# Turned rows evicted by two engines, a regrouped routing chain and one early gate quarter in a hybrid attention and mixture-of-experts layer

**Profile.** One profiled execution on the slowest core, in us unless ns is written; L12 is line 12 of the kernel. 1 busy time (PEld: TensorE's weight loads), 2 busy tenths in 40 slices (PEclk: granted clock), 3 DMA queues, 4 the chain that ended last, 5 costly groups with the idle time before them and its releaser, 6 DMA issues.

```text
span 1545.3 us, 16783 instructions
## 1 busy us (share of the span) xinstructions
PE 1481.5 (96%) x6612; PEld 997.6 (65%) x6612; DVE 679.2 (44%) x932; ACT 507.2 (33%) x691; POOL 53.9 (3%) x62
## 2 busy tenths in 40 slices
PE   7999999999999999999999999899998999999893
PEld 6887788888777888888888886533433433343331
DVE  5546665467656555454545655610112021211226
ACT  4444444455544444434444434300200200020011
POOL 0000000043300000000000000000000000000000
PEclk9999999999999999999999999999999999999996
DMA  9554555544444555555555965099999999999993
GB/s 304 186 170 161 165 179 196 171 162 161 139 137 136 175 180 190 191 191 192 194 193 182 384 223 168 32 410 420 388 416 418 394 419 418 419 393 417 420 400 128
DMA packets 132205, 394.88 MB, mean 256 GB/s; under 512 B 13216, under 2 KB 15904, under 8 KB 107552
## 3 DMA queue, kind: packets, MB, share of 16 engines
q1 hardware_dynamic: 123264, 384.46, 67.2%
q10 hardware_dynamic: 8864, 9.37, 1.8%
HBM read 391.71 MB, written 2.10 MB: 255 GB/s over the span
## 4 chain that ended last, share of the span: by engine, by line
PE 61%; issue 37%; DVE 1%; DMA 1%; ACT 0%; SPq 0%; ACTq 0%; POOLq 0%; DVEq 0%; POOL 0%
PE bank L470 18%; PE bank L471 18%; PE bank L475 18%; PE bank L765 1%; PE bank L497 1%; PE bank L628 1%; PE bank L650 1%; DMA w_ring<-in_w_in_dram 1%; PE bank L562 1%; PE bank L641 0%; PE bank L677 0%; PE bank L676 0%; DVE res L2117 0%; DVE res L2123 0%; PE bank L735 0%
## 5 line engine op out<-in xcount | busy, mean ns | idle before, releaser
L1463 DVE TENSOR_TENSOR w_lo<-w_ring,w_hi 128x1024 fp32r<-128x1024 f32 (+1 forms) x312 | 381.9, 1226 | 307.3 <-ACT w_hi L1057 306.4
L1057 ACT ACTIVATE w_hi<-w_ring 128x1024 fp32r<-128x1024 f32 (+1 forms) x312 | 327.2, 1050 | 317.5 <-PE bank L475 313.8
L470 PE MATMUL bank<-w_hi,xT_hi 128*128 128x512 f32 (+1 forms) x864 | 346.5, 401 | 4.0 <-ACT w_hi L1057 4.0
L471 PE MATMUL bank<-w_hi,xT_lo 128*128 128x512 f32 (+1 forms) x864 | 334.9, 388 | 0.0
L894 PE MATMUL bank<-moe_ring,xg 128*64 128x512 f32 x1024 | 227.5, 595 | 14.4 <-DMA moe_ring<-in_w_up_dram 8.5
L475 PE MATMUL bank<-w_lo,xT_hi 128*128 128x512 f32 (+1 forms) x864 | 229.3, 387 | 0.0
L470 PEld LDWEIGHTS bank<-w_hi,xT_hi 128*128 128x128 f32 x864 | 162.3, 188 | 40.7 <-issue 7.6
L471 PEld LDWEIGHTS bank<-w_hi,xT_lo 128*128 128x128 f32 x864 | 162.5, 188 | 32.4 <-issue 1.9
L475 PEld LDWEIGHTS bank<-w_lo,xT_hi 128*128 128x128 f32 x864 | 161.6, 188 | 33.3
L894 PEld LDWEIGHTS bank<-moe_ring,xg 128*64 128x64 f32 x1024 | 73.8, 137 | 162.1 <-issue 160.7
L934 PE MATMUL bank<-moe_ring,moe_hiddenT 128*64 128x512 f32 x448 | 99.5, 594 | 2.3 <-DMA moe_ring<-in_w_down_dram 2.3
(11 more groups left out here) (272 smaller groups left out, 1341.3 us busy)
## 6 DMA issues: line engine op xcount, KB each, us to landing
w_ring<-in_w_in_dram SPq DMA_DIRECT2D x104, 1024.0 KB, 5.0
moe_ring<-in_w_gate_dram SPq DMA_DIRECT2D x64, 1024.0 KB, 11.8
moe_ring<-in_w_up_dram SPq DMA_DIRECT2D x64, 1024.0 KB, 12.9
moe_ring<-in_w_down_dram SPq DMA_DIRECT2D x64, 1024.0 KB, 12.8
w_ring<-in_w_proj_a_dram SPq DMA_DIRECT2D x16, 1024.0 KB, 5.0
w_ring<-in_w_proj_m_dram SPq DMA_DIRECT2D x16, 1024.0 KB, 5.0
w_ring<-in_w_out_dram SPq DMA_DIRECT2D x16, 1024.0 KB, 5.8
moe_ring<-in_w_ple_gate_dram SPq DMA_DIRECT2D x14, 1024.0 KB, 10.7
```

The source lines that it names most:

```text
L470: mm(b, lh(k, m), WH[:, s, kk, 0:width], start=start and kk == 0, stop=False)
L471: mm(b, ll(k, m), WH[:, s, kk, 0:width], start=False, stop=False)
L1057: fn(WH[:, h % 4, :, 0:width], W32[:, h // 2, 2 * (h % 2):2 * (h % 2) + 2, 0:width], ACT.Copy).then_inc(hi_ready, 1)
L1463: v.tensor_tensor(WL[:, h % 4, :, 0:width], W32[:, h // 2, 2 * (h % 2):2 * (h % 2) + 2, 0:width], WH[:, h % 4, :, 0:width].bitcast(F32), A ...
```

**Starting point.**

- time, median of 3 runs: 1547.38 us (1546.85 to 1547.40)
- profiled execution: 1547.02 us, span 1545.3 us
- TensorE busy / VectorE / ScalarE: 1481.5 / 679.2 / 507.2 us
- 960 to 980 us: DMA share 0.00; VectorE busy 17.99 of 20 us
- 980 to 1000 us: DMA share 0.00; granted TensorE clock 0.83
- 1050 to 1100 us: DMA share 1.02, 419 GB/s; TensorE busy 47.46 of 50 us
- 1100 to 1150 us: DMA share 0.96, 392 GB/s; TensorE busy 49.45 of 50 us
- TensorE waits for a ring load at L894 from 1000 us: 8.5 us in 7 waits

**Computes.**

```python
h = layer_norm(DN_ALPHA * h + mix @ w_out[l], ln1_g[l], ln1_b[l])
ff = hier_moe(h, w_grp[l], b_grp[l], w_exp[l], b_exp[l], w_gate[l], w_up[l], w_down[l])
ple = (p[l] @ w_ple[l]) * jax.nn.sigmoid(h @ w_ple_gate[l])
h = layer_norm(DN_ALPHA * h + ff + ple, ln2_g[l], ln2_b[l])

def hier_moe(x, ...):              # 4 groups of 4 experts, FF 512
    grp_prob = softmax(xf @ w_grp + b_grp); g_p, g_idx = top_k(grp_prob, 1)
    exp_logits = (xf @ w_exp + b_exp).reshape(-1, 4, 4)
    in_grp = take_along_axis(exp_logits, g_idx[:, :, None], axis=1)[:, 0]
    e_p, e_idx = top_k(softmax(in_grp), 2); e_p = e_p / sum(e_p)
    combine = ...                  # group probability times expert weight, 16 columns
    hg = einsum('td,edf->tef', xt, w_gate); hu = einsum('td,edf->tef', xt, w_up)
    return einsum('tef,efd->td', silu(hg) * hu * combine[:, :, None], w_down)
```

**Modification.** The gate quarters loaded ahead of the ring go from two to one, so the ring has one more load, used behind slots 1, 3 and 5 of the first expert pair (2 and 5 before). Turned tiles are evicted by ScalarE (even steps) and VectorE (odd steps). The router and its turn stand right behind the row turns, with bank 4 and 5 in place of 6 and 7; VectorE copies the router rows in place of ScalarE. The routing chain picks the group's logits with two wide multiplies and two reductions in place of eight narrow operations, and forms the distances for the exponentials behind the expert choice. Embedding products 4 and 5 stand behind the router, 6 and 7 behind the early gate quarter. The low half 0 moves from ahead of the chain to behind it, and the low half 1 from ahead of `combine` to behind it. The tables of a gather are signalled in two parts. The embedding weights move to another place in SBUF.

```diff
-RING, EARLY = 8, 2
+RING, EARLY = 8, 1
-CHUNKS_IN = (("up", 0, 2), ("up", 0, 5), ("up", 1, 2), ("up", 1, 5), ("up", 2, 5), ("down", 1, 1), ("up", 3, 5),
+CHUNKS_IN = (("up", 0, 1), ("up", 0, 3), ("up", 0, 5), ("up", 1, 2), ("up", 1, 5), ("up", 2, 5), ("down", 1, 1),
...
-        wple = at("wple", [2, D], Z2 + 16384)
+        wple = at("wple", [2, D], Z3)
...
@@ TensorE
                 if i >= 2:
-                    pe.wait_ge(hT_ready, i - 1)
+                    pe.wait_ge(hT_dve if i % 2 else hT_act, i // 2)
...
             pe.wait_ge(pT_c, 1)
-            for n in range(6):
+            for n in range(4):
                 ple_product(n)
             for i in range(8):
                 row_turn(i)
-                if i == 2:
-                    ple_product(6)
-                if i == 5:
-                    ple_product(7)
+            router()
+            router_turn()
+            ple_product(4)
+            ple_product(5)
...
                 def after(q, t):
-                    if (q, t) == (0, 0):
-                        router_turn()
-                    if (q, t) == (1, 2):
+                    if (q, t) == (0, 2):
                         expert_counts()
...
                         mm(B[b0][:, c:c + P], selg[:, a, pair * P:pair * P + P], identR[:], start=True, stop=True)
+                last.then_inc(s, 1)
...
-            router()
             pe.wait_ge(bank_free[1], 20)
             ple_first()
+            ple_product(6)
+            ple_product(7)
             pe.wait_ge(bank_free[0], 21)
             gather(0)
@@ ScalarE
-            for n in range(6):
+            for n in range(4):
                 pp_copy(n)
+            ac.wait_ge(ln_in, 64)
+            for i in range(0, 8, 2):
+                ac.wait_ge(z_T, i + 1)
+                for k in (2 * i, 2 * i + 1):
+                    last = fn(hT[:, k, :], B[4][:, k % 2 * TOK:k % 2 * TOK + TOK], ACT.Identity, bias=lbc[:, k:k + 1],
+                              scale=lgc[:, k:k + 1])
+                last.then_inc(hT_act, 1)
             high(0)
+            pp_copy(4)
+            pp_copy(5)
+            high(1)
             pp_copy(6)
-            high(1)
             pp_copy(7)
-            ac.wait_ge(r_part, 1)
-            fn(rrow[:], B[6][:, 0:TOK], ACT.Copy).then_inc(r_row, 1)
             ac.wait_ge(r_one, 1)
-            fn(r2[:, 0:8], r1[:, 0:8], ACT.Exp).then_inc(r_exp, 1)
+            fn(r2[:, 0:8], gd, ACT.Exp).then_inc(r_exp, 1)
             ac.wait_ge(r_log, 1)
-            fn(r4[:, 0:8], r3[:, 0:8], ACT.Exp).then_inc(r_exp, 1)
+            fn(r2[:, 8:16], ed, ACT.Exp).then_inc(r_exp, 1)
@@ VectorE
-            for i in range(8):
+            for i in range(1, 8, 2):
                 normed_turned(i)
...
             def combine():
+                dv.wait_ge(r_exp, 1)
+                link(v.tensor_reduce(gp[:, 0:2], two(r2[:, 0:8]), AX, ALU.add))
                 dv.wait_ge(r_exp, 2)
...
-            h1_low(0)
-            router_logits()
-            best_group(0)
-            best_group(1)
-            group_one_hot()
-            expert_logits(0)
-            expert_logits(1)
-            group_prob()
-            best_experts(0)
-            best_experts(1)
-            experts_one_hot()
-            h1_low(1)
-            combine()
+            router_logits()
+            best(0, 1, mg, r3)
+            best(1, 1, mg, r3)
+            group_one_hot()
+            expert_logits()
+            best(0, 2, me, r1)
+            best(1, 2, me, r1)
+            experts_one_hot()
+            distances()
+            h1_low(0)
+            combine()
+            h1_low(1)
             slots()
             select(0)
```

More of the change, by code:

```diff
@@ L63 @@
 SLOTS_OF = {"up": UP_SLOTS, "down": DOWN_SLOTS}
-CHUNKS_IN = (("up", 0, 2), ("up", 0, 5), ("up", 1, 2), ("up", 1, 5), ("up", 2, 5), ("down", 1, 1), ("up", 3, 5),
-             ("up", 4, 5), ("down", 3, 1), ("up", 5, 5), ("up", 6, 5), ("down", 5, 1), ("up", 7, 5), ("down", 6, 1))
+CHUNKS_IN = (("up", 0, 1), ("up", 0, 3), ("up", 0, 5), ("up", 1, 2), ("up", 1, 5), ("up", 2, 5), ("down", 1, 1),
+             ("up", 3, 5), ("up", 4, 5), ("down", 3, 1), ("up", 5, 5), ("up", 6, 5), ("down", 5, 1), ("up", 7, 5),
+             ("down", 6, 1))
 CHUNK_OF = {at: i for i, at in enumerate(CHUNKS_IN)}
@@ L232, in build @@
         tk8, r1, r2, r3, r4 = tiny(8), tiny(32), tiny(32), tiny(32), tiny(16)
+        mg, me, gd, ed = tiny(16), tiny(16), tiny(8), tiny(8)
         oneh, combw, gp, top2 = tiny(8), tiny(8), tiny(4), tiny(8)
@@ L267, in build @@
         nrm_a, nrm_g, nrm_done = sem("norm_scaled"), sem("norm_gained"), sem("norm_done")
-        z_ready, z_T, hT_ready, rows_scaled = sem("z_ready"), sem("z_T"), sem("hT_ready"), sem("rows_scaled")
+        z_ready, z_T, hT_act, hT_dve, rows_scaled = (sem("z_ready"), sem("z_T"), sem("hT_act"), sem("hT_dve"),
+                                                     sem("rows_scaled"))
         wr_zero, r_part = sem("wr_zero"), sem("r_part")
@@ L784, in router @@
                 pe.wait_ge(r_in, 32)
-                pe.wait_ge(hT_ready, 8)
-                pe.wait_ge(pp_c, 7)
+                pe.wait_ge(hT_act, 4)
+                pe.wait_ge(hT_dve, 4)
                 for k in range(KT):
                     j = 32 * (k % 4)
-                    last = mm(B[6][j:j + 32, 0:TOK], wr[:, k, :], hT[:, k, :], start=k < 4, stop=k >= KT - 4)
+                    last = mm(B[4][j:j + 32, 0:TOK], wr[:, k, :], hT[:, k, :], start=k < 4, stop=k >= KT - 4)
                 last.then_inc(r_part, 1)
@@ L794, in router_turn @@
                 pe.wait_ge(r_row, 1)
-                pe.wait_ge(pp_c, 8)
                 for a in range(NT):
-                    last = mm(B[7][:, 20 * a:20 * a + 20], rrow[:, a * P:a * P + P], fold[:, 0:20], start=True, stop=True)
+                    last = mm(B[5][:, 20 * a:20 * a + 20], rrow[:, a * P:a * P + P], fold[:, 0:20], start=True, stop=True)
                 last.then_inc(r_mm, 1)
             pe.wait_ge(pT_c, 1)
-            for n in range(6):
+            for n in range(4):
                 ple_product(n)
@@ L804, in _ @@
                 row_turn(i)
-                if i == 2:
-                    ple_product(6)
-                if i == 5:
-                    ple_product(7)
+            router()
+            router_turn()
+            ple_product(4)
+            ple_product(5)
             def expert_counts():
                 pe.wait_ge(r_took, 1)
-                c, one, two = B[7][:, P:2 * P], took[:, 0:NE], took[:, NE:2 * NE]
+                c, one, two = B[5][:, P:2 * P], took[:, 0:NE], took[:, NE:2 * NE]
                 mm(c[:, 0:NE], upper[:], one, start=True, stop=True)
@@ L861, in tables @@
                         c = pair * TOK + a * P
-                        mm(B[b0][:, c:c + P], selg[:, a, pair * P:pair * P + P], identR[:], start=True, stop=True)
+                        last = mm(B[b0][:, c:c + P], selg[:, a, pair * P:pair * P + P], identR[:], start=True, stop=True)
+                last.then_inc(s, 1)
                 for pair in range(2):
@@ L1307, in high @@
                    ACT.Copy).then_inc(h1_hi, 1)
-            for n in range(6):
+            for n in range(4):
                 pp_copy(n)
+            ac.wait_ge(ln_in, 64)
[5 more added lines that the diff above has]
+                last.then_inc(hT_act, 1)
             high(0)
+            pp_copy(4)
+            pp_copy(5)
+            high(1)
             pp_copy(6)
-            high(1)
             pp_copy(7)
-            ac.wait_ge(r_part, 1)
-            fn(rrow[:], B[6][:, 0:TOK], ACT.Copy).then_inc(r_row, 1)
             ac.wait_ge(r_one, 1)
-            fn(r2[:, 0:8], r1[:, 0:8], ACT.Exp).then_inc(r_exp, 1)
+            fn(r2[:, 0:8], gd, ACT.Exp).then_inc(r_exp, 1)
             ac.wait_ge(r_log, 1)
-            fn(r4[:, 0:8], r3[:, 0:8], ACT.Exp).then_inc(r_exp, 1)
-            ac.wait_ge(ln_in, 64)
+            fn(r2[:, 8:16], ed, ACT.Exp).then_inc(r_exp, 1)
             fn(lng[:], lng[:], ACT.Copy, scale=ALPHA).then_inc(rows_scaled, 1)
@@ L1343, in ple_started, with tables @@
                 last.then_inc(ple_ev, 1)
-            def tables(s, dst, weights):
+            def tables(ready, r0, s, dst, weights):
+                ac.wait_ge(ready, r0 + 1)
                 fn(selT[:, dst, :, :], B[0][:, :].rearrange("p (n t) -> p n t", n=2), ACT.Copy).then_inc(s, 1)
+                ac.wait_ge(ready, r0 + 2)
                 for e in range(2):
@@ L1352, in group_tables @@
             def group_tables(g):
-                ac.wait_ge(selT_mm, g + 1)
                 if g >= 2:
@@ L1357, in group_tables @@
                     ac.wait_ge(e_gate, 2 * g - 2)
-                tables(selT_c, g % 2, cg[:, 2 * (g % 2):2 * (g % 2) + 2])
+                tables(selT_mm, 2 * g, selT_c, g % 2, cg[:, 2 * (g % 2):2 * (g % 2) + 2])
             def gained(i, b):
@@ L1427, in _ @@
                         j = GROUPS * r + g
-                        ac.wait_ge(o_selT, j + 1)
```

(55 more changed lines are left out.)

**Forecast.** The prediction took the weight ring, with DMA full at 412 GB/s, to set the pace from 1000 us; 2.3 us later expert products, 2.5 us extra load and 3 us idle DMA gave about 8 us: 1555 us, range 1548 to 1561.

**Outcome.** New time over old: 1.0024, so close to no change.

The changed kernel takes 1550.74 us (median of 12 executions, 1549.9 to 1552.2) against 1547.39 us of the kernel before beside it: a ratio of 1.0024, 95% interval 1.0016 to 1.0031. It is 3.35 us slower. The profiled executions differ by as much: their spans are 1545.3 us before and 1548.7 us after (1547.02 and 1550.47 us by their own times).

The account below looks back on a forecast made before the run.

Parts of the forecast that it names:

- The direction: Whole kernel: slower by over 0.2%, chance 0.78; within 0.2%, 0.12; faster by over 0.2%, 0.1.
- the path by which the gather comes later: Before the first gather: products 6 and 7 behind the early chunk delay ScalarE's exponentials to 976.5 us, then combine and second low half.
- the sum: Whole kernel: 2.3 us later expert products, 2.5 us extra load and 3 us idle DMA make about 8 us.
- The start of the expert products: First expert product: about 2.3 us later than in the kernel before.
- The gather: First gather: starts near 984.4 us, 3 us later than before.
- The split signal of the tables: First gather: signalling its tables in two parts gives 0.7 us back.
- One more load of 1 MB in the ring: Expert stage: 2.5 us of DMA time, plus some 3 us in which the ring stands full and the DMA idles.
- the premise that the DMA sets the pace: From 1000 us on: the weight ring sets the pace, with the DMA engines full at 412 GB/s.
- The forecast that little of the lost time comes back in the stage: Expert stage: of some 3 us in which the DMA idles, little comes back.
- the stretch from the last matmul to the end: Tail after the last matmul: the prediction's sum has no term for it.
- The way to a faster kernel that the prediction named: Exponentials don't hold up VectorE, gather starts 5.5 us earlier, expert stage hides all but the load's 2.5 us: 1544 us.

**Why the prediction was wrong.**

The direction was right, and so was the path by which the gather comes later; 1550.74 us lies within the range of 1548 to 1561. But the sum said about 8 us slower, and 3.35 was measured. Point by point:

- The main cause of the slower time is two costs, and each by itself is larger than the outcome. First, ScalarE's exponentials stood behind the evictions of embedding products 6 and 7, which TensorE makes behind the early gate quarter. So VectorE idled for 8.05 us, and the choice of experts, 10.1 us earlier than before, still led to a gather 2.61 us later. With the exponentials put ahead of those two evictions the kernel took 1542.66 us instead of 1550.74. Second, a gate quarter of 1 MB moved from ahead of the ring into it: with two quarters ahead of the ring again the kernel took 1544.79 us. Either one undone is faster than the kernel before.
- The start of the expert products was forecast 2.3 us later, and the traces have 2.29 us (996.22 to 998.51). The path was read rightly, by following each engine's own program order: what stands ahead of the exponentials on ScalarE, ahead of those evictions on TensorE, and behind `combine` on VectorE. That the number agrees to a hundredth is luck. The gather was forecast about 3 us later and came 2.61 us later. The split signal of the tables (ScalarE evicts the first while TensorE makes the second) was forecast to give 0.7 us back in it, and from the gather's start to the first expert product it took only 0.32 us less (14.42 instead of 14.74): the two errors cancel. The sum had no term for the clock: TensorE came to the gather out of 10.16 us of idling, with a granted clock of 0.50, and the first four turns took 1.09 us instead of 0.63. With the split signal alone in the kernel before, the clock was full at the gather's start, and the gather took 12.68 us.
- One more load of 1 MB in the ring was forecast at 2.5 us of transfer and 3 us in which the ring stands full, 5.5 together. From the first expert product to the second gather the stage grew by 5.89 us. The size was near, but the premise that the DMA sets the pace did not hold in this stretch. The window that it was read from (1008 to 1018 us of the kernel before) has the DMA full, but TensorE busy for 10.00 of 10 us as well. After the change TensorE was busy in the stretch for 98.63 of 98.66 us, where it had been busy for 91.45 of 92.77: its work grew by 7.18 us (the quarter's 16 matmuls take 7.03), its idle time could take in 1.29, and the rest is the 5.89. The DMA rate over the first 100 us of the stage fell from 410 to 384 GB/s.
- The first step that failed: that "the table signal gives 0.7 back", from signalling a gather's tables in two parts. That was counted for the first gather alone, but the same code runs in three later gathers, and in each of them TensorE had waited 0.69 us for ScalarE's eviction of the table. While TensorE gathers, it uses no ring slot: in the kernel before no load is issued between 1090 and 1104 us, and the DMA share falls to 0.74 between 1098 and 1108, so those waits lie on the path too. The three later parts of the stage shrank by 0.76, 0.95 and 0.72 us, 2.43 together. With the split signal alone the kernel before took 3.14 us less, and in its trace the same three parts shrank by 2.71. The forecast that little of the lost time comes back in the stage was wrong by this amount.
- The second step that failed was a term that the sum put at nothing without a reason: the stretch from the last matmul to the end was taken as fixed, and it shrank by 2.35 us. The gap at VectorE's jump over the unused overflow block was 1.54 us instead of 3.83, and ten tiny instructions more on VectorE brought 3.87 us back, with the kernel 2.23 us slower. The change got this from its shorter instruction stream on VectorE (922 instructions in the profile instead of 932), not from its aim.
- So the account closes: 2.29 and 5.89 lost, 2.43 and 2.35 given back, 3.40 us in the spans. Both terms that the prediction left out were gains, and that is why it came out more than twice too large.
- The way to a faster kernel that the prediction named, the exponentials not holding VectorE, is what moving two evictions brought: the gather then starts 7.7 us earlier than in the changed kernel, 5.1 earlier than before. The 1544 us given for it is near the 1542.66 measured, but not for the reason given, that the expert stage hides all but 2.5 us of the load: from the first expert product to the second gather that kernel still took 98.45 us, 5.7 more than before, and the later gathers and the end gave 4.3 back.

**What to carry to other kernels.**

A chain that is shortened on one engine can be worth nothing if the next link waits in another engine's queue behind work with a longer way: write down, for each instruction that the chain needs elsewhere, what stands ahead of it there, and what that waits for. Where two sides are near balance (here DMA at 410 GB/s and TensorE busy for 97 of 100 us), price moved work on both, stretch by stretch, and count a saved wait once for each time that its code runs. For differences of a few tenths of a per cent look at the parts that the change doesn't touch as well: the gap at a jump over an unused block moved by 2.3 us here.

**What was not expected of the hardware.**

The gap at VectorE's jump over the overflow block has two sizes, about 1.54 and 3.85 us, and which one appears changed with ten instructions of 128x8 elements placed some 550 us earlier. The Trainium skill (Runtime: NRT & Kernel Launch, section "Instruction fetch mechanics") says that a taken branch whose target isn't in the small window of instructions that is held must wait for a fetch of that target. The seven kernels do not speak against that rule (the gap has one of two sizes and goes with the length of the stream), but no row here ties a fetch to that gap.

The granted clock of TensorE fell between the row turns and the router in the profiled executions of two kernels, out of the five that evict the turned rows by two engines. With the two engines evicting, TensorE turns rows for 1.17 us in each 1.83 or so and waits for the rest. In the kernel with the tables signalled together its timeline shows what followed:

```profile
953.53 1.17 PE L782 MATMUL bank<-ident,res 128*128 128x128 f32 x8 [0.66 <-ACT h1T L1316]
955.88 3.61 PE L792 MATMUL bank<-h1T,w_router 128*32 128x256 f32 x32 [1.18 <-DVE h1T L1843]
```

In the changed kernel the same router products took 1.93 us at full clock. The granted clock between 956 and 960 us was 0.58 in the one and 1.00 in the other, and the gather started 1.64 us later, the whole of the loss. So behind the same stage of short matmuls with waits between them the clock was at the lower level (1.2 GHz) in two of five profiles and at the full 2.4 GHz in three. What decides between the two is not shown. A longer idle time had the same end: after 10.16 us without work, in the changed kernel, the gather began at 0.50.
